# Encoder layer on eight cores: input projection regrouped, banded attention interleaved with it

**Profiler page.** How to read it: one execution, slowest core, us unless ns; L and a number is a source line. 1 busy time by engine, 2 the same in 40 slices (tenths; PEclk the granted TensorE clock), 3 DMA queues, 4 the chain that set the end, 5 groups by cost and what they waited for, 6 DMA issues and landing times.

```text
span 474.3 us, 6574 instructions; the slowest of 8 cores (466.4 to 474.3 us)
## 1 busy us (share of the span) xinstructions
PE 427.2 (90%) x2370; PEld 366.0 (77%) x2370; DVE 340.8 (72%) x508; ACT 263.7 (56%) x408; POOL 127.6 (27%) x93
## 2 busy tenths in 40 slices
PE   1668769999988789999999998999999999999995
PEld 0658669999867667777888888888888888888873
DVE  2498986779888768898654877777867766666644
ACT  4342436867537857778778355544465544445522
POOL 5077620222304628696775000000000000000000
PEclk9959879999959988999999999999999999999999
DMA  7574435896550000400001943564557555656302
GB/s 228 188 249 155 134 108 206 275 289 235 121 192 1 2 0 1 178 0 1 1 2 54 340 138 114 193 202 160 178 183 229 209 178 184 190 191 205 120 0 88
DMA packets 21613, 67.83 MB, mean 143 GB/s; under 512 B 4644, under 2 KB 6309, under 8 KB 20558
## 3 DMA queue, kind: packets, MB, share of 16 engines
q1 hardware_dynamic: 21488, 67.35, 43.0%
q10 hardware_dynamic: 94, 0.07, 0.2%
HBM read 66.33 MB, written 1.06 MB: 142 GB/s over the span
## 4 chain that ended last, share of the span: by engine, by line
PE 69%; DVE 11%; DMA 8%; ACT 4%; issue 3%; DVEq 3%; POOL 1%; SPq 1%; POOLq 0%; ACTq 0%
PE ps L1414 12%; PE ps L113 9%; PE ps L115 9%; PE ps L114 9%; PE ps L1415 6%; DMA sb_raw<-in_x_chunks 4%; PE ps L995 3%; PE ps L996 3%; PE ps L1060 3%; PE ps L1070 3%; DMA sb_raw<-in_w_in 2%; PE ps L978 2%; DVE sb_ring L196 2%; PE ps L554 1%; DVEq L484 1%
## 5 line engine op out<-in xcount | busy, mean ns | idle before, releaser
L196 DVE TENSOR_TENSOR sb_ring<-sb_raw,sb_ring 128x1024 fp32r<-128x1024 f32 x92 | 108.7, 1221 | 23.1 <-ACT sb_ring L183 22.7
L183 ACT ACTIVATE sb_ring<-sb_raw 128x1024 fp32r<-128x1024 f32 x96 | 96.8, 1048 | 15.2 <-POOL sb_raw L136 6.0
L1414 PE MATMUL ps<-sb_kt,sb_ring 128*128 128x512 f32 (+1 forms) x280 | 94.1, 386 | 0.0
L113 PE MATMUL ps<-sb_ring 128*128 128x256 f32 x224 | 68.0, 304 | 11.9 <-DVE sb_ring L200 8.1
L1415 PE MATMUL ps<-sb_kt,sb_ring 128*128 128x256 f32 (+1 forms) x280 | 75.7, 271 | 0.0
L114 PE MATMUL ps<-sb_ring 128*128 128x256 f32 x224 | 66.0, 295 | 0.0
L115 PE MATMUL ps<-sb_ring 128*128 128x256 f32 x224 | 65.9, 294 | 0.0
L1414 PEld LDWEIGHTS ps<-sb_kt,sb_ring 128*128 128x128 f32 x280 | 52.6, 188 | 10.6
L113 PEld LDWEIGHTS ps<-sb_ring 128*128 128x128 f32 x224 | 46.0, 205 | 14.3 <-DVE sb_ring L200 8.6
L1415 PEld LDWEIGHTS ps<-sb_kt,sb_ring 128*128 128x128 f32 x280 | 52.9, 189 | 1.1
L113 PE MATMUL ps<-sb_ring,sb_act_t 128*128 128x512 f32 x128 | 50.4, 394 | 2.9 <-DVE sb_act_f L1342 1.8
(11 more groups left out here) (168 smaller groups left out, 819.1 us busy)
## 6 DMA issues: line engine op xcount, KB each, us to landing
sb_raw<-in_w_up SPq DMA_DIRECT2D x32, 512.0 KB, 3.8
sb_raw<-in_w_down SPq DMA_DIRECT2D x32, 512.0 KB, 4.5
sb_raw<-in_x_chunks SPq DMA_DIRECT2D x16, 512.0 KB, 6.9
sb_arena<-in_x_rows SPq DMA_DIRECT2D x8, 1024.0 KB, 7.1
sb_raw<-in_w_in SPq DMA_DIRECT2D x12, 512.0 KB, 5.0
sb_raw<-in_w_o SPq DMA_DIRECT2D x8, 512.0 KB, 9.4
sb_arena<-bias_row SPq DMA_DIRECT2D x1, 1536.0 KB, 9.5
sb_x_own<-in_x_own SPq DMA_DIRECT2D x1, 1024.0 KB, 4.9
```

The costliest lines, as they stand in the source:

```text
L113: nc.tensor.matmul(out, stat_hi, mov_hi, start=first, stop=False)
L183: nc.scalar.activation(ring[:, slot_of(i), 0], raw[:, i % RAW], ACT.Copy).then_inc(hi_made, 1)
L196: nc.vector.tensor_tensor(ring[:, slot_of(i), 1], raw[:, i % RAW], ring[:, slot_of(i), 0].bitcast(F32), ALU.subtract).then_inc(lo_made, 1)
L1414: nc.tensor.matmul(product(m)[:, :, tokens], ring[:, slot, 0, w], h_t[:, :, kk, tokens], start=kk == 0, stop=False)
```

**Starting point.**

- measured, median of 3 runs: 477.55 us (475.95 to 491.79)
- the profiled execution: 476.49 us, span of its slowest core 474.3 us
- TensorE busy: 427.2 us, 90% of the span (weight loads 366.0 us, beside it)
- VectorE busy: 340.8 us, 72%
- ScalarE busy: 263.7 us, 56%
- GpSimd busy: 127.6 us, 27%
- granted TensorE clock, mean of the slowest core: 0.960

**Computes.**

```python
# D_MODEL 1024, SEQ 2048, HEAD_DIM 64; 8 global + 8 banded heads, 2 key/value heads each; D_FF 4096
h = rmsnorm(x, g_pre_mix)
qa, ka, va, qb, kb, vb = split(h @ w_in)            # 512, 128, 128, 512, 128, 128 columns
# A: global attention over all 2048 keys, q and k normalised per head, then axial rotary
qa, ka = axial_rope(rmsnorm(qa, gq)), axial_rope(rmsnorm(ka, gk))
out_a = softmax(qa @ ka.T * 64**-0.5) @ va
# B: 128-query blocks over 384 keys, |i-j| <= 128, bias by distance, one sink logit per head
s = where(valid, qb @ kb.T * 64**-0.5 + bias, -1e30)
m = maximum(max(s), sink)
out_b = exp(s - m) / (sum(exp(s - m)) + exp(sink - m)) @ vb
x = x + rmsnorm(concat(out_a, out_b) @ w_o, g_post_mix)
x = x + rmsnorm(relu(rmsnorm(x, g_pre_ffn) @ w_up)**2 @ w_down, g_post_ffn)
```

**Patch.** The projection is regrouped into 512-column groups: one group holds global keys, global values, banded keys and banded values, one the global queries and one the banded queries. The own chunk and the chunk around it are multiplied with the whole key and value group first, then the own chunk with the two query groups; the other six chunks still take 256 columns. Weights come in quarters along the contraction, and ScalarE and VectorE apply the gain to all of them; GpSimd scales none. Rotary is now two products read straight from the projection's accumulator, an addition and one scaling; for the six later chunks the last two are on GpSimd. The banded blocks are no stage of their own: 24 slots (six chunks, four quarters each) hold a quarter of a chunk's product and, at fixed offsets, the parts of a banded block. The first row maxima of the global attention are taken over 1024 keys at once instead of 512. Splitting the first half of `w_o` moves from the banded stage into the steps of the global attention. The bias comes in two halves, and the squares of x, the tables and the scratch tiles have new places.

```diff
+W_KT = PIECE // NB
+QUARTERS = KT // W_KT
+HEADS2 = NG * HD
+WIDE = 4
+UNITS = WIDE + CHUNKS - 2
...
+def in_pieces():
+    order = [("g", 0), ("x", 0, 0), ("g", 1), ("g", 2), ("x", 0, 1), ("g", 3), ("x", 1, 0), ("x", 1, 1)]
+    order += [(name, q) for name in ("qa", "qb") for q in range(QUARTERS)]
+    return order + [("x", c, half) for c in range(2, CHUNKS) for half in range(2)]
...
+POSTS = [("kb", U_OWN, 0), ("ka", U_OWN, 0), ("kb", U_AROUND, 1), ("ka", U_AROUND, 1)]
+POSTS += [(name, unit, (g, t)) for name, unit in (("qa", U_QA), ("qb", U_QB)) for g in range(NG) for t in range(OT)]
+POSTS += [("ka", WIDE + c - 2, c) for c in range(2, CHUNKS)]
...
+BLOCK_AT = [4, 11, 18, 24]
+FIRST_AT = [14, 16, 20, 22]
...
-    def scale(pool, i):
-
-        pool.wait_ge(loaded[i % RAW], 16 * (i // RAW + 1))
-        piece = raw[:, i % RAW].rearrange("p (k c) -> p k c", c=OWN)
-        first = (PIECE // OWN) * part_of(i)[1]
-        gain = g_pre[:, first:first + PIECE // OWN].unsqueeze(2)
-        nc.gpsimd.tensor_tensor(piece, piece, spread(gain, [P, PIECE // OWN, OWN]), ALU.mult).then_inc(scaled, 1)
...
+        for j, cols, gain in gain_parts(i):
+            last = nc.scalar.activation(hi[:, j], raw[:, i % RAW, cols], ACT.Copy, scale=gain)
...
-            nc.vector.tensor_tensor(to, product_heads(n), spread(rows_of(head_rstd, n).unsqueeze(3), [P, OT, h, HD]),
-                                    ALU.mult).then_inc(unit_taken, 1)
...
-            plain, swapped = by_head(head_sq, n), by_head(tmp, n)
-            pair = "p h (a j f) -> p h a j f"
-            for j in range(2):
-                sv = s_table.rearrange("p t c -> p (t c)").unsqueeze(1).rearrange(pair, a=2 * OT, j=2)[:, :, :, j]
-                nc.vector.tensor_tensor(swapped.rearrange(pair, a=2 * OT, j=2)[:, :, :, j], plain.rearrange(pair, a=2 * OT, j=2)[:, :, :, 1 - j],
-                                        spread(sv, [P, h, 2 * OT, HD // 4]), ALU.mult)
-            nc.vector.drain()
-            nc.vector.tensor_tensor(plain, plain, spread(c_table.rearrange("p t c -> p (t c)").unsqueeze(1), [P, h, OT * HD]), ALU.mult)
-            nc.vector.drain()
-            at_least(dve, turned, n)
-            flat = [spread(value.rearrange("p h (t c) -> p (h t) c", c=HD).unsqueeze(2), [P, OT * h, 2, HD]) for value in (plain, swapped)]
-            nc.vector.tensor_tensor(twice(n), flat[0], flat[1], ALU.add).then_inc(rot_made, 1)
...
+    def add_and_scale(eng, on, p):
+
+        eng.wait_ge(products_added, norm_number(p) - (0 if p < CHUNK_POST else Q_POSTS))
+        on.tensor_tensor(plain, plain, swapped, ALU.add)
+        eng.wait_ge(head_rstd_made, norm_number(p))
+        at_least(eng, turned, p - 1)
+        eng.drain()
+        value = plain.rearrange("p (i c) -> p i c", c=HD).unsqueeze(2)
+        factor = head_rstd[:].unsqueeze(2).unsqueeze(3)
+        to = rot[:, p % 2].rearrange("p (i e c) -> p i e c", e=2, c=HD)
+        on.tensor_tensor(to, spread(value, [P, OT * NG, 2, HD]), spread(factor, [P, OT * NG, 2, HD]), ALU.mult).then_inc(rot_made, 1)
...
+    def turned_products(dve, p):
+
+        n = POSTS[p][1]
+        dve.wait_ge(v_hi_made, n + 1 if n < U_QA else n - 1)
+        dve.wait_ge(own_tables_made if n == U_OWN else tables_made, 1)
+        at = rows(n)
+        for t in range(OT):
+            value = heads(p)[:, t].rearrange("p (h j c) -> p h j c", j=2, c=HD // 2)[:, :, ::-1]
+            factor = sin[:, at.start + t].rearrange("p (j c) -> p j c", j=2).unsqueeze(1)
+            to = swapped.rearrange("p (t h j c) -> p t h j c", t=OT, h=NG, j=2)[:, t]
+            nc.vector.tensor_tensor(to, value, spread(factor, [P, NG, 2, HD // 2]), ALU.mult)
+        nc.vector.tensor_reduce(head_ss[:].unsqueeze(2), plain.rearrange("p (i c) -> p i c", c=HD), AX, ALU.add)
+        dve.drain()
+        nc.vector.scalar_tensor_tensor(out=head_var[:].rearrange("p (t h) -> p t h", t=OT), in0=head_ss[:].rearrange("p (t h) -> p t h", t=OT),
+                                       scalar=1.0 / HD, in1=spread(eps_var[:, at].unsqueeze(2), [P, OT, NG]), op0=ALU.mult, op1=ALU.add).then_inc(head_var_made, 1)
+        nc.vector.tensor_tensor(plain.rearrange("p (t h c) -> p t h c", t=OT, c=HD), by_head(heads(p)), spread(cos[:, at].unsqueeze(2), [P, OT, NG, HD]),
+                                ALU.mult).then_inc(products_added, 1)
...
+        if n < WIDE:
+            inner = [(kk, t) for kk in range(W_KT * q, W_KT * (q + 1)) for t in range(OT)]
+        else:
+            inner = [(kk, q // 2) for kk in range(q % 2 * KT // 2, (q % 2 + 1) * KT // 2)]
+        for kk, t in inner:
+            cols = slice(kk % 4 * OWN + t * P, kk % 4 * OWN + (t + 1) * P)
+            x_hi, x_lo = (ring[:, x_slots(x) + kk // 4, e, cols] for e in range(2))
+            name = "qa" if n == U_QA else "qb" if n == U_QB else "g"
+            w_hi, w_lo = (part[:, kk % W_KT] for part in parts_of_piece(PIECES.index((name, kk // W_KT))))
+            if n >= WIDE:
+                w_hi, w_lo = w_hi[:, 0:OWN], w_lo[:, 0:OWN]
+            done = three_passes(nc, product(n)[:, t], x_hi, x_lo, w_hi, w_lo, kk == 0, kk == KT - 1)
...
+    def on_tensor(pe, meanwhile):
+        for q in range(QUARTERS):
+            quarter(pe, U_OWN, q)
+        for q in range(QUARTERS):
+            quarter(pe, U_AROUND, q)
+            if q == 0:
+                meanwhile(pe)
+            if q == 1:
+                turn(pe, 0)
+            if q == 3:
+                turn(pe, 1)
+        for q in range(QUARTERS):
+            quarter(pe, U_QA, q)
+            if q == 1:
+                turn(pe, 2)
+            if q == 3:
+                turn(pe, 3)
+        for q in range(QUARTERS):
+            quarter(pe, U_QB, q)
+            if q >= 2:
+                turn(pe, q + 2)
...
+    def on_gpsimd(pool):
+        for z in range(END):
+            u, q = divmod(z, QUARTERS)
+            if q == 0 and u > 0:
+                proj["chunk_post_on_gpsimd"](pool, CHUNK_POST + u - 1)
+            if z == 0:
+                proj["minus_row"](pool)
+            if q == 2:
+                proj["row_stats"](pool, u + 2)
+            for n, at in enumerate(BLOCK_AT):
+                if z == at + 2:
+                    window["gap"](pool, n)
+                if z == at + 4:
+                    window["denominator"](pool, n)
+        proj["chunk_post_on_gpsimd"](pool, CHUNK_POST + CHUNKS - 3)
+        window["gap"](pool, OT * NG - 1)
+        window["denominator"](pool, OT * NG - 1)
+
...
+    def on_tensor(pe):
+        for z in range(END):
+            u, q = divmod(z, QUARTERS)
+            proj["quarter"](pe, WIDE + u, q)
+            if z == 0:
+                for p in range(QA_POST + 2, QB_POST):
+                    proj["turn"](pe, p)
+                pe.wait_ge(k["fold_made"], 1)
+            if z == 1:
+                for p in range(QB_POST, QB_POST + 2):
+                    proj["turn"](pe, p)
+            if z in (2, 3):
+                proj["turn"](pe, QB_POST + z)
+            if q == 2 and u > 0:
+                proj["turn"](pe, CHUNK_POST + u - 1)
+            for n, at in enumerate(BLOCK_AT):
+                if z in (at, at + 1):
+                    for h in range(2 * (z - at), 2 * (z - at) + 2):
+                        window["scores"](pe, n, h)
+                for j in range(3):
+                    if z == at + 3 + j:
+                        window["turn_probs"](pe, n, j)
+                if z == at + 5:
+                    window["weigh"](pe, n, 0)
+                if z == at + 6:
+                    for j in range(1, 3):
+                        window["weigh"](pe, n, j)
+                if z == at + 8:
+                    window["fold_o"](pe, n)
+            for i, at in enumerate(FIRST_AT):
+                if z == at:
+                    world["multiply_first"](pe, i)
...
+                if u == BESIDE_AT + 2:
+                    low_beside(pool, P_PIECES + n)
...
-            proj["tensor"](pe, -1)
-            bias["tensor"](pe)
-            for step in range(proj["steps"] - 1):
-                proj["tensor"](pe, step)
-            pe.wait_ge(k["fold_made"], 1)
-            for i in range(2):
-                window["scores"](pe, 0, i)
-                world["multiply_first"](pe, i)
-            proj["tensor"](pe, proj["steps"] - 1)
-            window["tensor"](pe, world["multiply_first"], lambda eng, m: world["max_products"](eng, 1, m),
-                             lambda eng, u: world["scores"](eng, 0, u))
+            proj["tensor"](pe, bias["tensor"])
+            beside["tensor"](pe)
```

More of the change, by code:

```diff
@@ L174, in high @@
[L174 to L183, removed]
+        act.wait_ge(loaded[i % RAW], 16 * (i // RAW + 1))
@@ L184, in high @@
+        slot_free(act, i)
+        hi, _ = parts(i)
+        if not is_weight(i):
+            nc.scalar.activation(hi, raw[:, i % RAW], ACT.Copy).then_inc(hi_made, 1)
             return
@@ L237, in project @@
[L237 to L243, removed]
-    def product(n):
```

(143 more changed lines are left out.)

1157 lines of the change are left out of this document (586 added, 571 removed).

**Outcome.** New time over old: 1.042, so slower.

The changed kernel takes 497.55 us (median of 4 runs, 496.75 to 499.08) where the kernel before took 478.44 us beside it (475.95 to 491.79): 1.042 times the time, 95% interval 1.0365 to 1.0478. The profiled execution spans 495.4 us on its slowest core. TensorE is busy for 433.8 us (88%), VectorE 320.9 us (65%), ScalarE 266.3 us (54%), GpSimd 133.5 us (27%).

What follows compares the result with a forecast made beforehand. TensorE's own work (about 45 us) and loads were to bound the first stretch, in-order interleaving and the last block's exposed chain to hold the second at 76 us. 477.5 - 14 - 14 + 2 = 451.5; predicted 452 us, range 438 to 467.

Steps and rivals of the forecast that it cites:

- Between row-chunk products this chain is hidden: Banded part, 84 to 174 us: its maximum, exponential, turn and weighing hide between products; 90 us becomes 76, 14 us saved.
- The work is near 60 us: TensorE, 84 to 174 us: its work at 0.12 us per 256 columns comes to near 60 us.
- VectorE's sum is near 65 us: VectorE, 84 to 174 us: giving addition and final scaling to GpSimd brings its 73 us busy time near 65 us.
- 12 to 84 us, from 72 to 58 us: First projection stretch: without GpSimd's scaling and with keys first, it falls from 72 to 58 us, 14 us saved.
- mostly vanish: TensorE's 11.8 us of waits at the turns were to go mostly, without the scaling and with keys first.
- The group width alone is worth little: Projection: 512-column groups stream as many columns with fewer weight loads, so width alone gains little; no size given.
- Two more operations per step on GpSimd cost the global part 2 us: Global attention: two more GpSimd operations per step cost 2 us; the part otherwise stays.
- The other side as named: Slots wait for the slowest engine, GpSimd's rotary slows VectorE: 105 us instead of 76, 494 us total; slower given 0.06.

**Why the prediction was wrong.**

**The main cause.** The six later row chunks and the stage behind them took 88.3 us before the change and 117.0 us after, where the prediction, with its stretches cut a little differently, saw 14 us saved. It is not the interleaving that costs them. With all four banded blocks and the first maxima put back behind the chunks and the fetch order kept, the two stages still took 63.7 + 54.9 = 118.6 us and the kernel 503.7 us, 1.054 times before. So the regrouped chunks are slow by themselves, 63.7 us instead of 39.2, and the interleaving wins back next to nothing. The 24.5 us come apart by further runs in this serial form:

- 11.2 us for late x pieces. The queue of transfers fetches rows for the squares ahead of them. With the order turned round, the second to the sixth chunk took 42.7 us instead of 53.9 (but the first 16.4 us, as its own rows then came late).
- 6.7 us for the addition and scaling of the keys on GpSimd. Put on VectorE, these five chunks took 36.0 us instead of 42.7.
- 3.0 us are left against the 33.0 us of the kernel before; no run tells their cause.
- 3.6 us in the first chunk, 9.8 us instead of 6.2. In the changed kernel (9.9 us) TensorE spends 3.8 us of it on turns, mostly of queries; in the kernel before, whose queries were turned by then, 0.6 us.

The stage behind the chunks is 5.8 us longer than before in this form. In the interleaved kernel as made, the chunks' 40.2 us more are the same kinds of loss and moved work: 8.5 us for late x pieces (fetched ahead of the rows from the fourth chunk of the order on, the chunk stage took 70.9 us instead of 79.4 and the kernel 489.5 us, 1.024 times before instead of 1.042), about 13 us for the regrouped chunks by themselves (9.7 and 3.7), and 18.4 us for the banded steps (61.1 us with them, 42.7 without, for the second to the sixth chunk at one fetch order); by about as much (19.3 us) the stage behind is shorter. Here GpSimd's keys do not set the pace: with their addition on VectorE the interleaved chunks took 81 to 88 us instead of 76 to 81.

**"Between row-chunk products this chain is hidden", 84 to 174 us from 90 to 76.** This step failed, in two ways. First, it read the banded part as a chain with TensorE mostly waiting. In the kernel before, TensorE works for 40.1 of those 49.1 us and is idle for 9.0. Hidden chains could have given back about those 9 us and some of the half clock, never TensorE's own work; over both stages that own time was 78.1 of 88.3 us. The runs are plain: with the x pieces ahead of the rows, all four blocks behind the chunks gave 59.0 + 55.6 = 114.6 us, three of them between the products 78.2 + 36.3 = 114.5. TensorE was idle for 26.3 us in the one and 26.8 in the other: almost nothing was hidden. With the fetch order of the change it was 118.6 against 117.0 us on this core, and 4 us in the median of the cores, where 14 us were forecast. Second, and larger, the sum has no term for what regrouping does to the chunks: it lets them run at the products' pace, and they took 24.5 us more, as above (some 3 us of it turns that moved there). The idle time over both stages rose from 10.2 to 28.4 us.

**"The work is near 60 us", "VectorE's sum is near 65 us".** The second was close: VectorE is busy 47.5 + 21.3 = 68.8 us in the two stages. But 117 us passed. Sums of busy time bound the time from below; the time itself depends on what stands behind what in the in-order queues. A slot has banded steps and chunk steps on three engines, each in front of the next one's, and the first late input stops them all: when ScalarE waited 6.10 us for an x piece, a copy of turned probabilities behind it waited too, and TensorE 3.97 us for that copy. The 60 us for TensorE were too small as well, since they left the short matmuls at the products' pace. Starts at full clock lie 0.12 us apart for 256 columns, but 0.11 for 128 and for 64, 0.18 for 384 and 0.23 for 512; with the 544 matmuls of the trace before from 84 to 174 us that is about 72 us, an estimate.

**The clock.** More idle time came with a lower clock. The granted clock is 1.00 in the chunks before and 0.91 after; behind the chunks it is 0.86 before, and 0.72 after (156.8 to 194.4 us). Stretches at 1.2 GHz instead of 2.4 GHz grew from 14 to 35 us over the two stages. The longest begins at 179.9 us and lasts 17.1 us; from 156.8 us to its start TensorE is idle for 9.1 of 23.1 us. The prediction's sum has no term for the clock in these stages.

The rows of that stage, after (timeline of TensorE, GpSimd, ScalarE):

```profile
166.68 1.97 PE L801 MATMUL ps<-sb_fold,sb_arena 128*128 128x64 f32 x8 [4.11 <-ACT sb_arena L853]
168.44 1.06 PE L601 MATMUL ps<-sb_ident,sb_arena 128*128 128x128 f32 x4
161.85 1.04 POOL L395 TENSOR_TENSOR sb_arena<-sb_arena,sb_head_rstd 128x512 f32<-128x512 f32 x1
163.55 0.61 ACT L836 ACTIVATE sb_arena<-sb_arena,sb_neg_max 128x384 f32<-128x384 f32 x1 [5.31 <-DVE sb_neg_max L817]
166.05 0.57 ACT L853 ACTIVATE sb_arena<-ps 128x512 f32<-128x512 f32 x1
```

The last keys are ready to be turned at 162.9 us (L395) but are turned at 168.44, behind a fold (L801) whose copy (L853) stands behind ScalarE's exponentials. In the kernel before, the last chunk's keys went through that chain under four banded blocks. After, one block is left to cover it. Moving the last keys ahead of the exponentials, on top of the earlier fetch order, shortened the stage from 36.3 to 34.0 us.

**"12 to 84 us, from 72 to 58 us".** Right in direction, too large in size. With GpSimd's scaling gone the 128x128 rotary step on VectorE fell from 1468 to 286 ns (it now also reads one operand from PSUM), VectorE's busy time in the stage from 59.0 to 41.2 us (35 was forecast), and the stage became 11.5 us shorter (14 was forecast), 4.0 to 13.1 us on the eight cores. Some 3 us of that are turns of queries that moved into the first chunk. The waits at the turns, 11.8 us up to 225 us and 9.7 us of them in this stage, did not "mostly vanish": two turns still waited 8.2 us in it. All this rests on the two traces; no run took the scaling away alone.

**"The group width alone is worth little".** Right: 512 columns start every 0.23 us, 256 every 0.12.

**"Two more operations per step on GpSimd cost the global part 2 us".** About right: from the first weighing to the first product of the output projection it was 3 us longer (79.8 us before, 82.8 after), and TensorE's last wait before that product is for GpSimd:

```profile
276.63 1.12 PE L1324 MATMUL ps<-sb_arena,sb_consts 128*128 128x512 f32 x2 [1.71 <-POOL sb_arena L1147]
```

**The other side as named**, slots that wait for the slowest engine and 105 us for chunks and banded part, with 494 us in all, came near the measured 497.55 us, in part by luck: it had the first stage not shortened (it was, by 11.5 us), and the two stages at 105 us (they took 117.0). Its reason was half right. Slots do wait for each other, but VectorE was hardly slowed by GpSimd's rotary work in the interleaved chunks: its 128x1024 subtraction averaged 1319 ns against 1220 ns with GpSimd out of the way, 1 us in ten of them (1471 ns and 2.5 us with the blocks behind the chunks). It was given too small a chance because the forecast compared sums of busy time and never asked how long before each use its input is ready.

**Open.** Whether steps a slot further apart would bring the idle time of the interleaved form down, and whether the serial form with early rows, early x pieces and the keys' addition on VectorE would come down to the kernel before. Neither was tried. The builds with the blocks behind the chunks also take the first maxima through two PSUM banks only, so their 55 us in that stage, against 49.1 before, may be somewhat long, and the gain of interleaving that is read against them somewhat too large.

**What to carry to other kernels.**

Before placing one stage between the products of another, take the busiest engine's own time out of the stage to be moved: only its idle time (here 9 of 49 us), and what a lower clock costs it, can be hidden. Check apart from that whether the stage that is to hide it keeps its own pace in the new form; here it did not, by 24.5 us, before anything was put into it. Then write down, for each step put into an in-order queue, when its input is ready and what stands behind it; a fetch order or a slow helper engine that the old stage covered becomes a stop for every engine in the new one. Take the parts of such a change one at a time: here the first stage became 11.5 us shorter, and the stages behind it buried that.

**What was unexpected of the hardware.**

GpSimd and VectorE slow each other, in both directions. Timelines of GpSimd and VectorE in the first stage of the kernel after: the same addition and scaling on VectorE, first beside GpSimd's 4.36 us of table work, then without it.

```profile
42.37 4.36 POOL L376 TENSOR_TENSOR sb_arena<-sb_arena 128x896 f32<-128x896 f32 x2
43.20 1.57 DVE L388 TENSOR_TENSOR sb_arena<-sb_arena 128x256 f32<-128x256 f32 x1
44.84 2.45 DVE L395 TENSOR_TENSOR sb_arena<-sb_arena,sb_head_rstd 128x512 f32<-128x512 f32 x1
...
53.37 0.41 DVE L388 TENSOR_TENSOR sb_arena<-sb_arena 128x256 f32<-128x256 f32 x1
53.85 0.69 DVE L395 TENSOR_TENSOR sb_arena<-sb_arena,sb_head_rstd 128x512 f32<-128x512 f32 x1
```

VectorE's addition takes 0.41 us alone and 1.57 us beside GpSimd, its scaling 0.69 and 2.45 us. The other way round, GpSimd's own addition of that size takes 0.73 us while VectorE takes row maxima of scores in PSUM (kernel after) and 1.53 us beside VectorE's subtraction of two SBUF operands (the run with all blocks behind the chunks); its scaling takes 1.04 us and 1.84 us. In these traces it is mostly the instruction that starts into a running one that gets slow: of two such subtractions in that run the first, begun ahead of GpSimd's addition, took 1.22 us, as with GpSimd out of the way, and the second, begun during it, 1.76 us. GpSimd's addition and scaling:

```profile
160.98 0.73 POOL L388 TENSOR_TENSOR sb_arena<-sb_arena 128x256 f32<-128x256 f32 x1
```

```profile
113.38 1.53 POOL L392 TENSOR_TENSOR sb_arena<-sb_arena 128x256 f32<-128x256 f32 x1
115.05 1.84 POOL L399 TENSOR_TENSOR sb_arena<-sb_arena,sb_head_rstd 128x512 f32<-128x512 f32 x1
```

The Trainium skill, "GPSIMD Engine Reference", section "1. Specifications", says that GpSimd shares its SBUF interfaces with VectorE, with contention when a VectorE instruction has two SBUF inputs. The trace agrees: VectorE's addition, scaling and subtraction, which slow GpSimd or are slowed, read two operands from SBUF, and the row maxima, beside which GpSimd's addition took 0.73 us, read their scores from PSUM.
